# A pad at the start of SBUF: weight pieces and experts' tiles on multiples of 512 bytes, the mixer's on 448 modulo 512

## The edit

One tile of 96 float32 (384 bytes per partition) is allocated ahead of all others; the two small pads around `rows` and `par` go, `small` shrinks from 80 to 64 columns (two of its columns move), and one pad in the dense scope stays with a new name. No instruction is added or removed; only addresses change. Worked out from the shapes: `raw`, `w_hi`, `w_lo`, `res`, `xn`, `gain`, `act_hi` and `act_lo` start at 0 instead of 128 modulo 512 bytes; the experts' tiles (`xe_hi` to `a_lo`) and `kT`, `v` and `hpad` at 0 instead of 256; `stat`, `z` and the dense FFN's tiles at 448 instead of 192. `rows` starts 32 bytes past a multiple of 64, and did not before.

```diff
+        sb("to_512_bytes", [P, 96])
         raw = [sb(f"raw{i}", [P, PIECE]) for i in range(RAW)]
...
         cst = sb("cst", [P, C_ALL])
-        sb("to_64_bytes_cst", [P, 8])
         rows = sb("rows", [P, 3, P])
         par = sb("par", [P, NROW + 2 * NCW])
-        sb("to_64_bytes_par", [P, 8])
         pool_bd = sb("pool_bd", [P, 2 * NPOOL, P])
         wr = sb("wr", [P, KD, E])
-        small = sb("small", [P, 80])
+        small = sb("small", [P, 64])
...
-        rstd16 = small[:, 64:66]
+        rstd16 = small[:, 62:64]
...
-        sb("to_next_64_bytes", [P, 8], scope=dense)
+        sb("to_64_bytes", [P, 8], scope=dense)
         stat = sb("stat", [P, 8, S], scope=dense)
...
-            unread = iter(range(40, 64))
+            unread = iter(range(40, 62))
```

## The computation

```python
def mixer_block(h, w_in, ...):
    z = h @ w_in
    u_pool, u_s, gate_b, gate_c, conf_a, conf_gate = jnp.split(z, SPLITS, axis=-1)
    y_a = multiscale_pool(u_pool, pool_w, pool_scale)
    y_b = gate_b * causal_depthwise_conv(gate_c * u_s, sconv_w)
    hc = conf_a * jax.nn.sigmoid(conf_gate)
    hc = causal_depthwise_conv(hc, conf_w) + conf_b        # 31 taps
    y_c = jax.nn.silu(layer_norm(hc, conf_ln_g, conf_ln_b))
    y = jnp.concatenate([rms_norm(y_a, ...), rms_norm(y_b, ...), rms_norm(y_c, ...)], axis=-1)
    return y @ w_out

def swiglu(h, w_gu, w_down):
    g, u = jnp.split(h @ w_gu, 2, axis=-1)
    return (jax.nn.silu(g) * u) @ w_down

for l in range(DEPTH):
    x = x + mixer_block(rms_norm(x, mix_norm_g[l]), ...)
    x = x + memory_cross_attention(rms_norm(x, xattn_norm_g[l]), mem_k, mem_v, w_q[l], w_o[l])
    h = rms_norm(x, ffn_norm_g[l])
    x = x + (swiglu(h, ...) if l % 2 == 0 else moe_swiglu(h, w_router[0], w_gu_moe[0], w_down_moe[0]))
return rms_norm(x, final_norm_g)
```

## Baseline

| | before |
|---|---|
| median of 3 runs | 1617.25 us (1616.41 to 1618.69) |
| profiled execution | 1617.52 us, span 1615.7 us |
| PE (matmul) busy | 1544.6 us, 96% |
| VectorE (DVE) busy | 1268.5 us, 79% |
| ScalarE (ACT) busy | 1017.0 us, 63% |
| HBM read | 454.92 MB |

### Its profile

One profiled execution on the slowest core, in us unless ns is written; L12 is line 12 of the kernel. 1 busy time (PEld: TensorE's weight loads), 2 busy tenths in 40 slices (PEclk: granted clock), 3 DMA queues, 4 the chain that ended last, 5 costly groups with the idle time before them and its releaser, 6 DMA issues.

```text
span 1615.7 us, 21334 instructions
## 1 busy us (share of the span) xinstructions
PE 1544.6 (96%) x8019; PEld 1310.3 (81%) x8019; DVE 1268.5 (79%) x1022; ACT 1017.0 (63%) x880; POOL 66.8 (4%) x88
## 2 busy tenths in 40 slices
PE   6897999999898999999999999999999999999993
PEld 6896989999897977888888888888888888888883
DVE  5987656555678657888888888888888888888886
ACT  5344544333554656777777777777777777777774
POOL 3200023000020000000000000000000000000000
PEclk9998999999999998999999999999999999999997
DMA  9643449955442437999999999999999999999993
GB/s 350 219 157 115 159 161 334 338 183 183 157 155 80 144 118 264 377 364 372 388 368 358 387 367 359 386 367 359 386 352 370 384 373 360 387 370 358 386 364 128
DMA packets 211360, 476.06 MB, mean 295 GB/s; under 512 B 8081, under 2 KB 32834, under 8 KB 211312
## 3 DMA queue, kind: packets, MB, share of 16 engines
q1 hardware_dynamic: 203568, 448.82, 76.8%
q0 software_dynamic: 6304, 21.26, 4.0%
q10 hardware_dynamic: 1440, 5.31, 0.8%
HBM read 454.92 MB, written 20.45 MB: 294 GB/s over the span
## 4 chain that ended last, share of the span: by engine, by line
issue 61%; PE 31%; DVE 5%; ACT 1%; DMA 1%; POOL 0%; POOLq 0%; SPq 0%; DVEq 0%; ACTq 0%
PE bank L1495 6%; PE bank L1497 5%; PE bank L1496 5%; DVE z L1057 1%; PE bank L1508 1%; PE bank L1510 1%; DVE w_lo L368 1%; PE bank L1509 1%; PE bank L1731 1%; PE bank L1733 1%; PE bank L1732 1%; PE bank L1595 1%; PE bank L1667 1%; PE bank L1683 1%; PE bank L1618 1%
## 5 line engine op out<-in xcount | busy, mean ns | idle before, releaser
L368 DVE TENSOR_TENSOR w_lo<-raw,w_hi 128x2048 fp32r<-128x2048 f32 (+1 forms) x422 | 961.9, 2288 | 247.1 <-ACT w_hi L363 246.9
L363 ACT ACTIVATE w_hi<-raw 128x2048 fp32r<-128x2048 f32 (+1 forms) x422 | 806.9, 1913 | 271.0 <-PE bank L1820 113.0
L1818 PE MATMUL bank<-w_hi,xe_hi 128*128 128x512 f32 x896 | 358.8, 400 | 0.0
L1820 PE MATMUL bank<-w_hi,xe_lo 128*128 128x512 f32 x896 | 354.2, 395 | 0.0
L1819 PE MATMUL bank<-w_lo,xe_hi 128*128 128x512 f32 x896 | 353.8, 395 | 0.0
L1495 PE MATMUL bank<-act_hi,w_hi 128*128 128x256 f32 x816 | 234.8, 288 | 7.2 <-issue 4.2
L1497 PE MATMUL bank<-act_hi,w_lo 128*128 128x256 f32 x816 | 232.6, 285 | 0.0
L1496 PE MATMUL bank<-act_lo,w_hi 128*128 128x256 f32 x816 | 232.6, 285 | 0.0
L1818 PEld LDWEIGHTS bank<-w_hi,xe_hi 128*128 128x128 f32 x896 | 168.8, 188 | 40.3 <-DVE w_lo L368 2.7
L1820 PEld LDWEIGHTS bank<-w_hi,xe_lo 128*128 128x128 f32 x896 | 168.6, 188 | 40.1
L1819 PEld LDWEIGHTS bank<-w_lo,xe_hi 128*128 128x128 f32 x896 | 168.9, 189 | 38.0
(11 more groups left out here) (262 smaller groups left out, 1259.9 us busy)
## 6 DMA issues: line engine op xcount, KB each, us to landing
raw<-in_w_gu_moe_dram SPq DMA_DIRECT2D x227, 1024.0 KB, 6.7
raw<-in_w_down_moe_dram SPq DMA_DIRECT2D x112, 1024.0 KB, 6.5
raw<-in_w_gu_dense_dram SPq DMA_DIRECT2D x22, 1024.0 KB, 6.0
raw<-in_w_in_dram SPq DMA_DIRECT2D x16, 1024.0 KB, 9.2
raw<-in_w_down_dense_dram SPq DMA_DIRECT2D x11, 1024.0 KB, 6.3
x_sorted<-stat POOLq DMA_DIRECT2D x17, 512.0 KB, 12.2
raw<-in_w_mem_kv_dram SPq DMA_DIRECT2D x8, 1024.0 KB, 6.9
raw<-in_w_out_dram SPq DMA_DIRECT2D x8, 1024.0 KB, 4.9
```

The costliest lines, as they stand in the source:

```text
L363: nc.scalar.activation(w_hi[q % SPLIT][:, 0:n], raw[q % RAW][:, 0:n], ACT.Copy).then_inc(hi_done, 1)
L368: nc.vector.tensor_tensor(w_lo[q % SPLIT][:, 0:n], raw[q % RAW][:, 0:n], w_hi[q % SPLIT][:, 0:n].bitcast(F32), ALU.subtract).then_inc(lo_d ...
L1818: mm(dst, xe_hi[:, kk, :], hi[:, k, :], start=kk == 0, stop=False)
L1820: ins = mm(dst, xe_lo[:, kk, :], hi[:, k, :], start=False, stop=kk == KD - 1)
```

## Measured

Faster: a run takes 1.3% less time than it did.

The changed kernel takes 1596.39 us (median of 4 runs, 1596.11 to 1598.6), against 1617.49 us before (4 runs); the ratio is 0.9872, 95% interval 0.9855 to 0.9889. It is 1.3% faster, where no difference was forecast and the range went down to 1609.

What follows compares the result with a forecast made beforehand. The prediction took TensorE to bound the kernel, with matmul paces unchanged, so the terms summed to 0, with a little for start-ups in the mixer and router: 1616.5 us, 8 in 10 between 1609 and 1619.5.

Steps and rivals of the forecast that it cites:

- TensorE sets the time; the loads of weights from HBM and the splits on VectorE do not: Experts: TensorE is busy throughout; sooner transfers move nothing, and VectorE's 2290 ns splits, 246.7 us idle ahead, are off the path.
- The convolution's taps don't change: Layer 0: taps are on the path, all 138 take 66.7 us, most start at odd columns; 1% is worth 0.7 us.
- The pace of the matmuls stays: TensorE: 233 ns for 512 columns (some 4032 expert matmuls, about 940 us) and 120 ns for 256 stay; change 0.
- The strongest way to a faster kernel that was considered: Experts: reads get cheaper from a 512-byte boundary, 4032 x 2 ns = 8 us, for 1609 us; chance of faster 0.27.
- The mixer's tiles at 448 and `rows` at an odd 32 bytes cost 2 us at most: Mixer's tiles and rows: the new starts could slow few instructions, worth 2 us at most; chance of slower 0.11.

## Afterwards

### Why the prediction was wrong

**The main cause of the outcome** is how far TensorE's two operands stand apart in SBUF. In the experts, 4032 matmuls move 512 columns of weights past a stationary tile of activations. Before, the weights began at 128 modulo 512 bytes and the stationary tiles at 256, 128 apart, and the expert stage took 973.0 us; after, both begin at 0 and it takes 952.5 us, with TensorE full in both. With one pad of 384 bytes ahead of the experts' tiles and nothing else changed, both at 128, the stage took 952.3 us and the kernel 1597.63 us, all the gain but what runs vary by. With both at 256 the kernel took 1596.44 us. With the stationary tiles on multiples of 512 and the weights still 128 away, it took 1617.51 us, no gain at all.

- **TensorE sets the time; the loads of weights from HBM and the splits on VectorE do not: right.** It stayed busy for 199.85 of 200 us in the experts, with the DMA share at 1.00 in both kernels. VectorE's split stayed at 2290 ns; only its idle time shrank, from 246.7 to 226.8 us, as it follows TensorE.
- **The convolution's taps don't change: right**, 66.7 us in both.
- **The pace of the matmuls stays: the step that failed.** It was expected at 120 ns for 256 columns and 233 ns for 512. The 120 ns did stay; the operands there, weights and activations, kept a distance of 0. The 512-column pace in the experts went from 233 to 227 ns. The reason given, that hi and lo pieces shift by the same 384 bytes and that moving operands already began on multiples of 64, looks at one operand at a time. The experts' tiles moved by 256 against the weights' 384, and this difference is what paid. Nor did all moving operands begin on multiples of 64: the convolution's matmuls move `hpad` from any column on; they took 378 ns in the mean before and 378 to 379 after.
- **The strongest way to a faster kernel that was considered: right in direction, wrong in cause and size.** It put a gain down to a 512-byte start. It noted that the step grows by 113 ns from 256 to 512 columns, 6 more than the 107 that 256 columns take at 2.4 GHz, took this for 12 ns in a 512-column matmul, and supposed that a sixth of them goes: 2 ns, 8 us. The gain was 5.1 ns on average and 20.5 us, and it was those 6 ns that went: after the change the step is 227 ns, 107 above 120. And the boundary itself is worth nothing: with both operands at 256 modulo 512 nothing was lost.
- **The mixer's tiles at 448 and `rows` at an odd 32 bytes cost 2 us at most: right as a bound.** All before the experts got 1.0 us shorter (618.0 to 617.0 us). The dense down projection's 264 matmuls account for about that, 1.2 us by estimate: their operands went from 64 to 448 apart and their step from 233 to 229 ns.

The trace of before held the warning, though not the cause. The same 512-column matmul had a median duration of 389 ns where the stationary operand was `act_hi`, at the weights' own place, and 393 to 398 ns in the experts and the dense down projection. Equal shapes with unequal steps, on the engine that sets the time, were taken as one pace instead of being asked about.

The Trainium skill, TensorE: Matmul & The Clock Gate, section "Step-by-step: what each phase is for", says that TensorE reads SBUF through two independent ports, one for the moving operand and one for weight loads. Read alone, that would have the distance cost nothing; 973.4 us against 952.5 us of expert stage, at distances 128 and 0, differ from it, and the measurement decides. The Trainium skill, SBUF — State Buffer, section "SBUF: two separate sides", says that TensorE's SBUF ports never wait on another engine. The runs agree as far as they go: with the experts' tiles alone moved, the tiles of the split on ScalarE and VectorE kept their places and the gain was there; with stationary tiles at different distances in one kernel, the pace changed from one matmul to the next with TensorE's own operands (medians 389, 396 and 397 ns). No run moved other engines' tiles alone.

What stays open is the inside of it. In the run with different distances, a matmul was slow when the stationary operand being loaded during it stood 128 modulo 256 away (396 ns against 389) and when its own did (397 ns). That both matter is shown; that reads of SBUF meet, and where, is not.

### What to carry to other kernels

Where TensorE is full and fp32r matmuls move 512 columns, put stationary and moving tiles at the same address modulo 256 bytes; the absolute boundary didn't matter here (both at 0, 128 or 256 modulo 512: 952.3 to 952.5 us), so a small pad between groups of tiles may do, and a pad in front of all does nothing. Compare the steps of equal shapes across stages first: 6 ns of 233 is 2.6% of each such step on the engine that sets the time, and it shows only in the timeline or in the medians, not in the busy share. After adding or resizing any tile, work the distances out again.

### What the runs showed of the hardware that was not expected

- The price by distance (stationary less moving, modulo 512), in 512-column steps with fp32r operands: 0 and 256 bytes, 227 ns; 128, about 233; 384, slow as well, a median duration of 396 to 397 ns against 389 in one run; 448, 1.6 ns above the best on average; 64, seen in the dense down projection of before, 24 steps in 5.60 us, 233 ns. The same projection after the change, at 448, takes 24 steps in 5.49 us, 229 ns; for its 264 matmuls that is 1.2 us. No run gave such matmuls a distance that is not a multiple of 64.
- A single badly placed stationary operand slows two matmuls: the one during which it is loaded (396 ns) and its own (397 ns), in the one run that mixed distances.
- At the best distance a 512-column step is still 227 ns, where 512 columns at one per cycle of 2.4 GHz would be 213 (256 columns more, from 120 to 227 ns, do take 107 ns, which is that rate). No layout tried here came under it.
- Matmuls of plain float32 with 256 columns showed no such price. In the attention scores `kT` moves past a stationary part of `xn`; they stood 128 apart before and 0 after, and the duration stayed. The first line is of the kernel before, the second of the changed one; the columns are busy us, mean ns, idle before:

```profile
L1667 PE MATMUL bank<-kT,xn 128*128 128x256 f32 x64 | 14.7, 382 | 0.6 <-ACT xn L748 0.6
...
L1666 PE MATMUL bank<-kT,xn 128*128 128x256 f32 x64 | 14.7, 382 | 0.6 <-ACT xn L747 0.6
```

Whether it is the type or the number of columns that spares them, no run shows.
